# First modulation product with its operands exchanged

**Profile.** How to read it: one execution, slowest core, us unless ns; L and a number is a source line. 1 busy time by engine, 2 the same in 40 slices (tenths; PEclk the granted TensorE clock), 3 DMA queues, 4 the chain that set the end, 5 groups by cost and what they waited for, 6 DMA issues and landing times.

```text
span 2683.9 us, 37716 instructions
## 1 busy us (share of the span) xinstructions
PE 2533.0 (94%) x14972; PEld 1387.4 (52%) x14972; DVE 1680.4 (63%) x2894; ACT 983.7 (37%) x1886; POOL 421.0 (16%) x370
## 2 busy tenths in 40 slices
PE   7888989997998999989998999999999999999997
PEld 2444656643676868675544444444444444444443
DVE  6851545576977656556578778877866544454445
ACT  3844434457343424233445333423332222122112
POOL 0408446000100000021231110110110000000000
PEclk9999999998999999999999999999999999999999
DMA  7403322100000000040335343434337122212212
GB/s 228 135 19 129 98 91 82 22 22 7 25 20 10 17 18 18 34 111 17 95 102 184 109 146 118 145 111 143 124 123 269 50 80 87 87 44 87 87 59 63
DMA packets 145639, 229.11 MB, mean 85 GB/s; under 512 B 15128, under 2 KB 84248, under 8 KB 140856
## 3 DMA queue, kind: packets, MB, share of 16 engines
q1 hardware_dynamic: 140856, 209.93, 24.2%
q0 software_dynamic: 4608, 16.78, 2.0%
HBM read 163.60 MB, written 62.92 MB: 84 GB/s over the span
## 4 chain that ended last, share of the span: by engine, by line
PE 81%; DVE 8%; ACT 4%; issue 4%; DMA 1%; POOL 1%; SPq 0%; DVEq 0%; ACTq 0%; POOLq 0%
PE pb L2534 24%; PE pb L2471 22%; PE pb L316 12%; PE pb L325 5%; PE pb L2450 3%; PE pb L2400 2%; PE pb L2349 1%; DVE arena L1567 1%; PE pb L2289 1%; PE pb L2417 1%; PE pb L2418 1%; PE pb L295 1%; PE pb L2090 1%; PE pb L2366 1%; PE pb L2182 1%
## 5 line engine op out<-in xcount | busy, mean ns | idle before, releaser
L2534 PE MATMUL pb<-arena 128*128 128x512 f16 x3072 | 667.9, 379 | 0.0
L2471 PE MATMUL pb<-arena 128*128 128x512 f16 (+2 forms) x2760 | 590.2, 375 | 7.4 <-DVE arena L1922 4.1
L2534 PEld LDWEIGHTS pb<-arena 128*128 128x128 f16 x3072 | 300.5, 98 | 362.5
L2054 DVE SCALAR_TENSOR_TENSOR arena<-pb,arena 128x512 f32<-128x512 f32 x512 | 352.7, 691 | 184.8 <-PE pb L2534 184.1
L316 PE MATMUL pb<-arena 128*128 128x512 f16 (+1 forms) x1992 | 424.2, 374 | 16.6 <-ACT arena L1153 5.7
L2471 PEld LDWEIGHTS pb<-arena 128*128 128x128 f16 x2760 | 268.0, 98 | 324.6 <-issue 5.9
L316 PEld LDWEIGHTS pb<-arena 128*128 128x128 f16 x1992 | 196.2, 99 | 243.2 <-issue 21.4
L2029 DVE TENSOR_TENSOR arena<-arena,pb 128x512 f32<-128x512 f32 x224 | 149.4, 684 | 251.1 <-PE pb L2471 251.1
L1305 ACT ACTIVATE arena<-arena 128x512 f32<-128x512 f32 x256 | 160.6, 627 | 172.8 <-DVE arena L2029 168.7
L1305 ACT ACTIVATE arena<-pb 128x512 f32<-128x512 f32 x32 | 19.1, 596 | 511.7 <-PE pb L2471 510.9
L1922 DVE SCALAR_TENSOR_TENSOR arena<-arena 128x512 f16<-128x512 f32 (+1 forms) x144 | 170.6, 1203 | 11.7 <-ACT arena L1252 11.4
(11 more groups left out here) (320 smaller groups left out, 3203.2 us busy)
## 6 DMA issues: line engine op xcount, KB each, us to landing
w1x<-arena SPq DMA_DIRECT2D x16, 1792.0 KB, 8.8
arena<-w1x SPq DMA_DIRECT2D x16, 1792.0 KB, 9.3
arena<-in_x SPq DMA_DIRECT2D x128, 128.0 KB, 4.1
arena<-in_ada_rest POOLq DMA_DIRECT2D x32, 512.0 KB, 4.0
arena<-in_mlp_w SPq DMA_DIRECT2D x64, 256.0 KB, 3.8
arena<-in_mlp_w SPq DMA_DIRECT2D x16, 1024.0 KB, 6.3
w2x<-arena SPq DMA_DIRECT2D x16, 1024.0 KB, 8.4
arena<-w2x SPq DMA_DIRECT2D x16, 1024.0 KB, 4.9
```

Source lines behind the costliest of these rows:

```text
L2054: dve.scalar_tensor_tensor(xs, pb[:, 4 + n % 4, :], 1.0 / (WS * AS), xs, ALU.mult, ALU.add).then_inc(S("acc"), 1)
L2471: mm = pe.matmul(pb[:, up_bank(g, j), c], W1P[g % 2][WDEST[a]][0][:, ws, P * k:P * k + P], token_op(b, L // 2, c)[:, k, hs, :], start=(k = ...
L2534: mm = pe.matmul(pb[:, 4 + n % 4, :], ACTP[sl][:, 2 * f + th, hs, P * tt:P * tt + P], W2P[sl][:, f, ws, BLK * dh:BLK * dh + BLK], start=(f ...
```

**Starting point.**

| what | value |
|---|---|
| time, median of 3 runs | 2682.4 us (2680.49 to 2684.11) |
| the profiled execution | 2685.68 us, span 2683.9 us, granted clock 0.976 |
| TensorE busy (matmul) | 2533.0 us, 94% of the span |
| weight load of TensorE, busy | 1387.4 us, 52% |
| VectorE, ScalarE, GpSimd busy | 1680.4, 983.7, 421.0 us |
| chain that ended last, by engine | TensorE 81%, VectorE 8%, ScalarE 4%, issue 4% |
| granted clock 20 to 40, 40 to 60, 60 to 80 us | 0.89, 1.00, 0.91 |

**Computes.**

```python
mod   = (silu(c)     @ ada_w + ada_b).reshape(B, 1, 6, D)     # D = 1024
mod_c = (silu(c_ctx) @ ada_w + ada_b).reshape(1, 1, 6, D)
hx = rmsnorm(x, norm1_g)   * (1 + mod[:, :, 1])   + mod[:, :, 0]      # 2048 tokens
hc = rmsnorm(ctx, norm1_g) * (1 + mod_c[:, :, 1]) + mod_c[:, :, 0]    # 256 tokens
_, y = token_mixer(hc, hx, ...)       # Hyena, mLSTM, RG-LRU, output projection
x = x + mod[:, :, 2] * y
x = x + mod[:, :, 5] * sq_relu_mlp(modulate(x, norm2_g, mod, 3), mlp_w1, mlp_w2)
return rmsnorm(x, final_g)
```

**Modification.** The pieces of the matrix become stationary (128 x 128, f32) and the two vectors move: for each of the 16 pieces of 128 output columns, eight products of two columns each, summed in PSUM. The result stands in columns in the PSUM bank that `modulation` reads. The four copies on ScalarE, the buffer `arow` and the 16 small transposes go, and ScalarE's squares of tokens 0 and 1 follow directly on the sines. The counts of one semaphore move by one. The blocks keep their places in TensorE's order.

```diff
-        arow = view(104, [2 * D])
-        ABK = (1, 7, 0, 6)
...
-            for b in range(4):
-                if b == 3:
-                    for t in range(2):
-                        token_square(t)
-                act.wait_ge(S("ada_mm"), b + 1)
-                act.activation(arow[0:2, b * BLK:(b + 1) * BLK], pb[0:2, ABK[b], :], ACT.Copy).then_inc(S("ada_ev"), 1)
+            for t in range(2):
+                token_square(t)
...
             def modulation():
-                dve.wait_ge(S("ada_mm"), 5)
+                dve.wait_ge(S("ada_mm"), 4)
...
             def ada_block(b):
                 pe.wait_ge(S(f"ada_in{b}"), 16)
-                for k in range(KT):
-                    mm = pe.matmul(pb[0:2, ABK[b], :], cvec[:, k, :], ada_in[b][:, k, :], start=(k == 0), stop=(k == KT - 1))
+                for i in range(4 * b, 4 * b + 4):
+                    for k in range(KT):
+                        mm = pe.matmul(pb[:, 1, 2 * i:2 * i + 2], ada_in[b][:, k, P * (i % 4):P * (i % 4) + P], cvec[:, k, :],
+                                       start=(k == 0), stop=(k == KT - 1))
                 mm.then_inc(S("ada_mm"), 1)
...
-            def ada_columns():
-                pe.wait_ge(S("ada_ev"), 4)
-                for i in range(2 * KT):
-                    mm = pe.transpose(pb[:, 1, 2 * i:2 * i + 2], arow[0:2, P * i:P * i + P], ident[0:2, 0:2])
-                mm.then_inc(S("ada_mm"), 1)
...
                 if t == 0:
-                    ada_columns()
                     pe.wait_ge(S("f_sin"), 2 * NB)
```

More of the change, by code:

```diff
@@ L1573, in mod_sums @@
                 r = slice(2 * SUMS[part].start, 2 * SUMS[part].stop)
-                dve.wait_ge(S("ada_mm"), 6 + part)
+                dve.wait_ge(S("ada_mm"), 5 + part)
                 dve.tensor_tensor(modR[:, r], pb[:, SUM_BANK[part], r], col("adab", 2 * KT + r.start, r.stop - r.start), ALU.add
```

**After the run.** Change in run time: +0.94%.

The changed kernel takes 2707.37 us (median of 4 runs, 2703.02 to 2714.32) against 2682.39 us: 25 us more, ratio 1.0094 with a 95% interval of 1.0080 to 1.0109. The profiled execution took 2708.23 us, span 2706.4 us.

What follows compares the result with a forecast made beforehand. TensorE was taken to bound the path, then VectorE's first normalised tile. The gain was at best 3.6 us, or some 5 with VectorE's wait; weighed against clock risk, 2.4 us was likeliest, giving 2680.0 us, range 2674.5 to 2685.0.

Steps and rivals of the forecast that it cites:

- The product count doubles from 64 to 128: Modulation products on TensorE: 64 become 128, each moving 2 columns instead of 512; last two blocks 7.3 us, not 13.82.
- The price of 0.11 us: Cost per thin modulation product on TensorE, taken from 24 one-column products of a 128x128 f32 piece in 2.73 us.
- If part of the 64 runs at half speed, they take 10 to 14 us: Last two modulation blocks on TensorE: lower clock for part would cost 10 to 14 us and nearly double the first transposes.
- The way to the slower side: TensorE: thin products hold the lower clock, blocks take 7 us as before, later transposes and filter products slow; loses some 3 us.
- Then the tokens bind: Before the token loop: VectorE's first normalised tile, at 53.2 us, binds; transposes end near 54.3 against 57.95, at best 3.6 us.
- Removing four copies on ScalarE and 16 small transposes: Before the token loop: three copies precede the first token's square (1.52 us); transposes took 1.07 us; tile about 1.4 us earlier.
- A shift here should arrive at the end almost whole: From the token loop's first filter products, at about 57.95 us, dependences carry a shift to the kernel's end almost whole.

Runs made afterwards that it cites:

- run 13: Not a run label: in "these run 13 to 27" the verb says the changed kernel's thin products run 13 to 27 us in one go.

**Why the prediction was wrong.**

Forecast were 2680.0 us with a range up to 2685.0; measured 2707.37. The main cause of the loss: the new form has four times as many entries on TensorE as the old one (256 against 64), each with a 128x128 f32 piece to load (at the full clock entries with 2 and with 128 moving columns followed each other at the same 0.112 us), and while TensorE did almost nothing but these thin products it ran at its lower clock, where they followed at 0.213 us. All 53.99 us of modulation products stand on the path, where 21.27 stood before and the second block's 7 us ran beside VectorE's work; from the first block to the first token transposes the path grew from 32.4 to 61.2 us. With 128 columns moving behind the same loads, the clock came up and the whole kernel took 2681.86 us, as long as the kernel before: the clock accounts for all 25 us. With the thin products unchanged and two of the old form behind each eight, 16 thin entries took 1.95 us in place of 3.42.

- **"The product count doubles from 64 to 128."** This step failed. It set entries of the trace against products of the code: the 64 were 32 f32 products at two entries each, and the 128 new products are 256 entries. The price of 0.11 us came from a group counted in entries too (24 of them for 12 products), so the sum had half of the entries: 7.3 us for the last two blocks, which at that price are 128 entries and about 14 us, as long as the 13.82 us of the old form. Measured were 27.10 us, twice that again, for the clock. At the full clock the change gains nothing in the products: with 128 columns moving the last two blocks took 14.29 us, and 128 thin entries at the 0.112 us measured at that clock would take 14.3 us (an estimate).
- **"If part of the 64 runs at half speed, they take 10 to 14 us."** The mechanism was right and the size was not: all of the last two blocks ran at the lower clock, 27.10 us. The evidence for the clock was in the trace of before: a pair of matmuls took 0.64 us behind 24 thin entries and 0.39 later. It was taken as a risk for a part of the products, though those 24 entries ran 2.73 us in one go, and these run 13 to 27.
- **The way to the slower side, thin products at the lower clock all along, "each block takes 7 us as before", 2686 us.** The right mechanism again, with the wrong count: each of the first two blocks took about 13.45 us, not 7.
- **"Then the tokens bind": VectorE's first normalised tile, at 53.2 us, was to be what TensorE waits for.** It wasn't. The first normalised tile was ready at 68.53 us and waited until 85.06 us for TensorE. VectorE's work for the filter network, which was to gain from an earlier end of the first block, waited 8.57 and 8.22 us instead, as its products stand behind the blocks in TensorE's order.
- **Removing four copies on ScalarE and 16 small transposes.** They did go, and the kernel with the wider products, which lacks them too, is no faster than the kernel before (ratio 0.9996, 0.9987 to 1.0005). In its trace TensorE reaches the first token transposes at 58.28 us, 2.4 us later than before, mostly as its first block ran partly at the lower clock (9.15 us for 64 entries, where the old block took 7.45); the 1.07 us of small transposes no longer stand behind them. What the four copies were worth alone is not shown: no run takes only them away.
- **"A shift here should arrive at the end almost whole."** Mostly right. The profiled executions stand 28.9 us apart at the first filter products of the token loop, 26.4 at 205 us, and 22.6 at the end; the medians of all runs are 25.0 apart. Some 2 us of it fall away between 759 and 1254 us of before (25.2 to 23.2), but with the wider products the same stretch gave 1.7 us too (0.2 to -1.5), so this seems to belong to the one execution of before and not to the change.

The Trainium skill, "TensorE: Matmul & The Clock Gate", section "LDWEIGHTS (loading the stationary operand)", gives the load's time as its columns over 1.2 GHz, by which 128 columns would be 107 ns (an estimate from that page). The measured pace is near it at the full clock, where thin entries followed each other at 0.112 us (the load's own record shows 192 ns), and not at the lower one, where it was 0.213; there the measurement decides.

**What to carry to other kernels.**

Exchanging the operands of a thin product turns time spent on moving columns into time spent on loading the stationary side: count how many 128x128 loads that makes, with both entries of an f32 product, and price each at the clock that these products themselves leave. Here a stream of such loads kept the engine busy from 22 to 85 us, and it ran at the lower clock all that time. Where such products can't be avoided, compare units like with like (entries with entries) and look in the old trace at what ran just behind a similar stretch.

**What the runs showed of the hardware.**

- TensorE was busy without a gap from 22 to 85 us and ran at half speed all that time: 0.905 us for a 128x512 f32 entry in between, against 0.43 for the same form at the full clock. The Trainium skill, "TensorE: Matmul & The Clock Gate", section "Why this matters for your kernels", advises to keep the engine continuously busy to get the full clock; being busy by the profile was not enough here.
- More work was faster: 128 entries that move 128 columns took 14.29 us at the full clock, 128 entries with 2 columns 27.10 us at the lower one.
- The granted clock of a profile can read 1.00 in a stretch that ran at half speed: from 22 to 85 us in the changed kernel, and in the first group of thin products with wide ones put between (16 entries in 3.42 us). A matmul of known size in the same stretch tells it, and the mean clock of the changed kernel's other executions (0.968 and 0.969 against 0.981) fits.
- A weight load of 128x128 f32 is shown as 190 to 192 ns at the full clock and 333 at the lower, while entries follow each other at 0.112 and 0.213 us: the shown durations overlap, and the pace is what counts.
